# Delta rule: one activation table set for Ln and Exp, and the last norm's Sqrt written as Ln and Exp

### What is the reference?

```python
def l2_norm(t):
    return t * lax.rsqrt(jnp.sum(t * t, axis=-1, keepdims=True) + EPS)

def gdn_scan(q, k, v, g, beta, s0):
    ...
    gcum = jnp.cumsum(g, axis=-1)
    decay = jnp.exp(jnp.where(incl, gcum[..., :, None] - gcum[..., None, :], -jnp.inf))
    k_beta = k * beta[..., None]
    a_strict = jnp.where(strict, jnp.einsum('bhcik,bhcjk->bhcij', k_beta, k) * decay, 0.0)
    sol = lax.linalg.triangular_solve(a_strict, rhs, left_side=True, lower=True, unit_diagonal=True)
    ...
    def step(S, inp):
        v_new = ui - jnp.einsum('bhqk,bhkv->bhqv', wi, S)
        o = jnp.einsum('bhqk,bhkv->bhqv', qd, S) + jnp.einsum('bhqs,bhsv->bhqv', ai, v_new)
        S = S * dec[..., None, None] + jnp.einsum('bhsk,bhsv->bhkv', ke, v_new)
        return S, o
    ...

def gdn_out_norm(o, z, w):
    bsz, L = o.shape[:2]
    o = o * lax.rsqrt(jnp.mean(o * o, axis=-1, keepdims=True) + EPS) * w.astype(jnp.float32)
    return o.reshape(bsz, L, GDN_WIDTH) * jax.nn.silu(z.astype(jnp.float32))
```

### What does the change do?

The scalar engine's queue of `gdn` opens with a load of the table set `natural_log_exp_and_others`, which holds both Ln and Exp. `root_o` computes the root's inverse as exp(-0.5 ln(var)) on ScalarE in two activations with a drain between, where it took Sqrt; the reciprocals that VectorE took of that Sqrt are gone, with their drains, and each `normalise` waits for its own part.

```diff
--- before.py
+++ after.py
@@ -9,6 +9,8 @@
 ACT = mybir.ActivationFunctionType
 ALU = mybir.AluOpType
 AX = mybir.AxisListType
+
+LN_EXP = "natural_log_exp_and_others"

 P = 128
 D = 2048
@@ -1488,7 +1490,7 @@
         ks_done, qs_done, r_ready, y_done, vp_ready, vn_ready = (
             two(n) for n in ("ks_done", "qs_done", "r_ready", "y_done", "vp_ready", "vn_ready"))
         ds_done, av_done, s_ready, oq_done, o_done = (two(n) for n in ("ds_done", "av_done", "s_ready", "oq_done", "o_done"))
-        o_zeroed, osq_ready, var_ready, std_ready, o_normed = (ph.sem(n) for n in ("o_zeroed", "osq_ready", "var_ready", "std_ready", "o_normed"))
+        o_zeroed, osq_ready, var_ready, rms_ready, o_normed = (ph.sem(n) for n in ("o_zeroed", "osq_ready", "var_ready", "rms_ready", "o_normed"))
         sd_ready = two("sd_ready")
         stored = ph.sem("stored")

@@ -1821,6 +1823,7 @@

             @block.scalar
             def _(act):
+                act.preload_act_table_set(LN_EXP)
                 act.wait_ge(eps_ready, 1)

                 def take(e):
@@ -1945,7 +1948,9 @@
                 def root_o(i, first, last):
                     act.wait_ge(var_ready, i * LCH + last)
                     part = var[:, first * HG:last * HG]
-                    act.activation(part, part, ACT.Sqrt).then_inc(std_ready, last - first)
+                    act.activation(part, part, ACT.Ln)
+                    act.drain()
+                    act.activation(part, part, ACT.Exp, scale=-0.5).then_inc(rms_ready, last - first)

                 def at_middle(i, t, v):

@@ -2161,14 +2166,9 @@
                     part = var[:, first * HG:last * HG]
                     dve.tensor_scalar(part, part, 1.0 / P, EPS, ALU.mult, ALU.add).then_inc(var_ready, last - first)

-                def reciprocals(i, first, last):
-                    dve.wait_ge(std_ready, i * LCH + last)
-                    part = var[:, first * HG:last * HG]
-                    dve.reciprocal(part, part)
-                    dve.drain()
-
-                def normalise(n):
+                def normalise(i, n):
                     c = ENDS[n]
+                    dve.wait_ge(rms_ready, i * LCH + n + 1)
                     dve.tensor_tensor(per_head(o[:, c, :]), per_head(o[:, c, :]), bc(var[:, n * HG:(n + 1) * HG], P, 2), ALU.mult).then_inc(o_normed, 1)

                 for d in range(2):
@@ -2209,9 +2209,8 @@
                         if i and (t, v) == (1, 5):
                             variance(i - 1, 0, LCH)
                         if i and (t, v) == (2, 1):
-                            reciprocals(i - 1, 0, LCH)
                             for n in range(LCH):
-                                normalise(n)
+                                normalise(i - 1, n)
                         if i + 1 < NG:
                             for n in CTX_SHIFTS.get((t, v), ()):
                                 shift_ctx(i + 1, n)
@@ -2240,10 +2239,8 @@
                 for n in range(2, LCH):
                     sum_last(n)
                 scaled_last(2)
-                for first in (0, 2):
-                    reciprocals(NG - 1, first, first + 2)
-                    normalise(first)
-                    normalise(first + 1)
+                for n in range(LCH):
+                    normalise(NG - 1, n)
                 for e in last_items:
                     take(e)

```

### Where does the old version spend its time?

The page is one execution under the profiler, slowest core; times in us unless marked ns, Lnnn a source line. Parts: engine busy times, 40 slices in busy tenths (PEclk is TensorE's granted clock), DMA queues, the critical chain, the costliest instruction groups (busy, mean ns, idle before and its releaser), DMA issues.

```text
span 3404.2 us, 52504 instructions
## 1 busy us (share of the span) xinstructions
PE 3266.5 (96%) x21470; PEld 2671.2 (78%) x21470; DVE 1687.9 (50%) x2820; ACT 1488.1 (44%) x2424; POOL 296.4 (9%) x311
## 2 busy tenths in 40 slices
PE   8999999999988989898899999999999999999999
PEld 5778888888877878786677777887877877788787
DVE  4655665666534656556554444334344444533432
ACT  4362442344346575333565554223246655532211
POOL 0000320130003423001000000000000000000010
PEclk9999999999999999899999999999999999999999
DMA  9922434434730102423322223234422222233242
GB/s 360 368 74 82 123 89 142 131 99 146 232 107 22 46 27 84 142 95 122 93 84 80 80 86 103 95 97 139 140 90 75 80 86 80 81 106 98 87 151 85
DMA packets 141519, 383.29 MB, mean 113 GB/s; under 512 B 15296, under 2 KB 23616, under 8 KB 141280
## 3 DMA queue, kind: packets, MB, share of 16 engines
q1 hardware_dynamic: 132880, 349.91, 31.6%
q0 software_dynamic: 8400, 30.02, 2.7%
HBM read 350.31 MB, written 29.56 MB: 112 GB/s over the span
## 4 chain that ended last, share of the span: by engine, by line
PE 55%; DVE 2%; ACT 1%; issue 1%; DVEq 0%; DMA 0%; POOL 0%; ACTq 0%
PE lay_acc L2592 42%; PE lay_acc L2629 3%; PE lay_sA L2709 1%; PE lay_sB L2629 1%; PE lay_sA L2629 1%; PE lay_ob L2727 1%; PE lay_tb L2688 1%; PE lay_om L2592 1%; PE lay_om L2737 0%; DVEq L3081 0%; PE lay_om L2609 0%; PE lay_nb L2670 0%; PE lay_sA L2609 0%; DVE all_x_sb L3082 0%; PE lay_sB L2609 0%
## 5 line engine op out<-in xcount | busy, mean ns | idle before, releaser
L2592 PE MATMUL lay_acc<-lay_u_hi,lay_whi 128*128 128x512 f32 x2144 | 852.4, 398 | 9.2 <-ACT lay_sq_hi L2835 9.2
L2592 PE MATMUL lay_acc<-lay_u_hi,lay_wlo 128*128 128x512 f32 x2144 | 838.9, 391 | 0.0
L2592 PE MATMUL lay_acc<-lay_u_lo,lay_whi 128*128 128x512 f32 x2144 | 837.9, 391 | 0.0
L3025 DVE TENSOR_TENSOR lay_wlo<-all_x_sb,lay_whi 128x1024 fp32r<-128x1024 f32 x320 | 399.9, 1251 | 481.5 <-ACT lay_whi L2809 480.7
L2809 ACT ACTIVATE lay_whi<-all_x_sb 128x1024 fp32r<-128x1024 f32 x320 | 337.2, 1056 | 580.4 <-PE lay_acc L2592 407.1
L2592 PEld LDWEIGHTS lay_acc<-lay_u_hi,lay_whi 128*128 128x128 f32 x2144 | 404.8, 189 | 106.4 <-ACT lay_sq_hi L2835 10.0
L2592 PEld LDWEIGHTS lay_acc<-lay_u_hi,lay_wlo 128*128 128x128 f32 x2144 | 404.5, 189 | 86.6
L2592 PEld LDWEIGHTS lay_acc<-lay_u_lo,lay_whi 128*128 128x128 f32 x2144 | 405.4, 189 | 81.7
L924 PE MATMUL proj_lat<-proj_u_hi,proj_whi 128*128 128x512 f32 x816 | 333.3, 408 | 1.1 <-DVE proj_wlo L1176 1.1
L924 PE MATMUL proj_lat<-proj_u_hi,proj_wlo 128*128 128x512 f32 x816 | 320.4, 393 | 0.0
L924 PE MATMUL proj_lat<-proj_u_lo,proj_whi 128*128 128x512 f32 x816 | 320.3, 392 | 0.0
(11 more groups left out here) (510 smaller groups left out, 5292.6 us busy)
## 6 DMA issues: line engine op xcount, KB each, us to landing
all_x_sb<-units_dram SPq DMA_DIRECT2D x288, 512.0 KB, 3.5
tokens_unit_stage<-in_units_dram SPq DMA_DIRECT2D x212, 256.0 KB, 2.7
front_stage<-in_w_ada_dram SPq DMA_DIRECT2D x64, 512.0 KB, 7.7
front_stage<-in_w_kv_dram SPq DMA_DIRECT2D x32, 512.0 KB, 6.3
tokens_kv_out<-in_w_ada_dram SPq DMA_DIRECT2D x64, 256.0 KB, 3.3
all_x_sb<-out_units_dram SPq DMA_DIRECT2D x32, 512.0 KB, 3.5
all_x_sb<-scr_arow SPq DMA_DIRECT2D x32, 256.0 KB, 4.6
all_x_sb<-in_xT_dram SPq DMA_DIRECT2D x4, 1536.0 KB, 10.1
```

The lines of the kernel that those rows point to most:

```text
L2592: mm = pe.matmul(bank_of(t)[:], w[:, i % SLOTS, k, :], u[:, kt, :], start=(kt == n == 0), stop=(kt == KT - 1 and n == 2))
L3025: dve.tensor_tensor(wlo[:, g % SLOTS, :, :], stage[:, g % DEEP, :, :], whi[:, g % SLOTS, :, :].bitcast(F32), ALU.subtract)\
```

### What were the times without the change?

| | |
|---|---|
| median time of 3 runs | 3409.47 us (3409.19 to 3409.76) |
| span of the profiled execution | 3404.2 us |
| TensorE busy, share of the span | 96% |
| VectorE busy | 50% |
| ScalarE busy | 44% |
| table loads on ScalarE in `gdn` (L1847 1, L1849 4, L1851 2, L1901 1, L1910 1, L1925 5, L1948 1) | 15, mean 1283 ns each |
| table loads by L2962, L2964, L2967, L2969 in `layers` | 4, mean 1283 ns each |
| longest wait of TensorE's L2609 for VectorE's L3222 | 12.5 us |

### Did it help?

The kernel now needs 0.77% less time.

The changed kernel takes 3383.77 us (3382.35 to 3387.12, 5 runs) where the kernel before took 3409.47 us (3408.01 to 3417.56, 5 runs beside it): a ratio of 0.9923, with a 95% interval of 0.9911 to 0.9935, so 22 to 30 us less and 25.7 us by the medians. The forecast was 3394 us with a range from 3388 to 3402.

The account below looks back on a forecast made before the run. It took ScalarE to bind two delta-rule stretches while TensorE idles. Terms 11 + 2 + 0.4 + 3.8 = 17 us, less 2 us, gave 3394 us, 8 times in 10 between 3388 and 3402.

Parts of the forecast that it names:

- 5 + 6 + 2 + 0.4: Delta rule: 5 and 6 us from its two stretches, 2 us from three loads at norms, 0.4 us at the tail.
- 2 us off: Whole sum: 2 us deducted for time that the masks on VectorE and TensorE's own work give back.
- the term of the layers: Opening of the layers: TensorE waits 12.5 us for a serial chain with four loads; 3 x 1.28 = 3.8 us come back.
- two stretches of the delta rule: Ln and Exp of k and q norms, once per head group: six loads each, 5 and 6 us of TensorE idle back.
- Two loads at the norm of the context's keys and the one ahead of the Sqrt: Delta rule: two loads ahead of the context's norm, one ahead of the Sqrt holding up a copy; 2 us together.
- The tail of the delta rule: End of the delta rule: the reciprocal goes, an Exp comes, the first pair is scaled earlier; 0.4 us.
- the chain's wait: Opening of the layers: TensorE's 12.5 us wait; three loads end it, the third in a VectorE wait with 1.31 us left.

### Why was the prediction right in its direction and too small?

The main cause of the 25.7 us is table loads of 1.28 us that leave ScalarE's queue in two stages: the delta rule, where ScalarE binds, and the opening of the layers behind it, which the diff doesn't touch. With the delta rule's part alone (the layers given their old table set back) the kernel took 3389.82 us, 17.7 us less than the kernel before beside it; with the layers' part alone (the kernel before, with the joint set loaded at the end of its delta rule) 3400.46 us, 7.0 us less.

The prediction was 3394 us, 15.5 us less than before, in a range from 3388 to 3402; measured were 3383.77 us, 25.7 us less.

The step that failed is the choice of the time that comes back. The prediction went by TensorE's idle time alone: 5 + 6 + 2 + 0.4 = 13.4 us for the delta rule. From the whole it took 2 us off, for time that VectorE's masks and TensorE's own work would give back. TensorE's own work did the opposite. In the delta rule its idle time fell by 10.29 us, near the 11.4 us left of these terms, and on top of that the same 7220 matmuls took 6.65 us less, at a mean granted clock of 0.97 where it had been 0.95. That is no chance of one pair of traces: the two executions with all 15 loads have 321.1 and 320.0 us of matmuls and 45.5 and 45.8 us of idle time there, and the four without the loads for Ln and Exp have 314.4 to 316.1 and 35.2 to 36.8 us. The second step that failed is the term of the layers: 3.8 us were forecast for four loads, and the part is worth 7.0 us by a run of its own, most of it at two further loads that the prediction did not count. Point by point:

- That ScalarE binds in two stretches of the delta rule, once per head group, was right. TensorE's waits for ScalarE's copies fell from 12.6 to 2.5 us, and the two stretches shrank from 28 and 30 us to 21.9 and 23.3 us. The prediction gave them 5 and 6 us, out of an idle time of 5.9 and 6.9 us; they were worth 6.1 and 6.7. That these lie so near is in part luck: only 4.4 and 4.6 us of idle time came back, and 1.7 and 2.1 us came from matmuls that ran at a granted clock of 1.00 in place of 0.94.
- Two loads at the norm of the context's keys and the one ahead of the Sqrt: predicted 2 us for the three. The step with the context's two became 2.8 us shorter in the traces, 1.3 us of it idle time and the rest the clock, which fell to 0.82 there before. With the layers' part alone, which keeps these two loads, the clock stayed at 1.00 in that step and it was only 1.3 us longer than in the changed kernel. The Sqrt's gave nothing that shows: the step that held its load took 30.55 us before and 30.61 us after, between the same two transpositions on VectorE, and with Sqrt and reciprocals put back the kernel took 3382.97 us, against 3383.77 us without them.
- The tail of the delta rule, without the reciprocal and with the first pair scaled earlier: predicted 0.4 us, 0.7 us by the traces.
- That the set stays loaded into the layers, and that loads there fall out, was right, and it is most of what the diff doesn't show. The size was wrong both ways. The count stopped at four loads; two more, at the first norm of the first layer, were gone, since no other set is asked for before them. And of the four, three were said to end the chain's wait, for 3.8 us; the opening's chain became 1.1 us shorter. Of the two loads ahead of ScalarE's first root some 1.5 us were on the path, since VectorE then needs a product of TensorE that was done only 1.4 us before that root. The load ahead of the second root held up nothing even before: VectorE came to that root 1.3 us after it was ready.
- The two loads that the prediction missed were the dear ones: 5.4 us from there to the first attention product. TensorE waited 0.62 + 3.05 us for this norm before and 0.79 us after, 2.9 us less. And behind the wait of before the clock fell to its lower level: the matmuls took 0.63 us instead of 0.39 to 0.40, and the tenth of the projection began 5.3 us after the wait's end instead of 2.9 us, 2.4 us more. With these two loads put back (and one more that they needed, which TensorE felt by 1.04 us) the kernel took 3387.88 us, and the waits and the slow matmuls were back. With the delta rule's part alone, which also has the two loads, the same part was 3.6 us longer than in the changed kernel, so their price lies between 3.6 and 5.4 us in these traces.
- The remaining 2.4 us of the two traces lie in the layers behind the attention's first product, where no instruction changed; TensorE's idle time there is the same (25.5 us), and its matmuls took 2.3 us less. 1.6 us of it is one place, the output projection of the second layer, where TensorE waited 2.79 us for VectorE in both traces and ran behind that at a granted clock of 0.89 before and 1.00 after. The prediction had no such term. What decides it was not found out.

By parts, the sum of the prediction was 13.4 - 2 for the delta rule and 3.8 for the layers, 15.2 us; the traces have 16.9, 6.5 (1.1 + 5.4) and 2.4. The range ended at 3388 us, 21.5 us below the kernel before. At their full length the loads that the prediction had counted come to 19 x 1.283 = 24.4 us, and with the two at the first norm to 21 x 1.283 = 26.9 us, a little over the 25.7 us measured. A range that reached to the count of all 21 would have held the result; one that reached to the 19 would have missed it by 1.3 us.

The Trainium skill's page "ScalarE: Activation LUTs", in its section "Table sets: the hidden batching unit", says that one set holds both exp and ln, so that a Ln and an Exp behind it need one load. The trace agrees, once that set is asked for by name: 1 load in the delta rule after, where there were 15 before, one of them for the Sqrt. The same page, under "What ACT_TABLE_LOAD costs", gives 1283 ns for the load and about 1380 ns for a drain with it, 2.66 us a switch. The load's 1283 ns is in every row here, but the activation behind it starts at once (one load began at 1227.49 us and took 1.28 us, and the next activation began at 1228.78 us), so a switch in this kernel is 1.3 us of ScalarE's queue; the measurement decides.

### What carries over to other kernels?

Count table loads in the whole trace, not in the function that you edit: the set that a stage leaves behind is the one that the next stage starts with, and one load in an idle moment took six out of a stage further on. For each load ask what comes last once it is gone. In a queue that binds, six loads of 7.7 us were worth 6.1 and 6.7 us; on a serial chain of three engines four loads of 5.1 us were worth 1.1 us; and ahead of a wait of TensorE two loads of 2.6 us were worth 3.6 to 5.4 us, since the clock fell behind the wait. Idle time of TensorE is not all that can come back: where its waits shorten, the granted clock can rise, and its own matmuls get shorter, here by 6.65 of the 16.9 us of the delta rule. So neither the idle time of a stretch nor the sum of the loads removed in it bounds what it gives, and a range should reach at least to the full count of the loads in the whole trace.

### What was not expected of the hardware?

- A wait of TensorE of 2.8 us ended in two ways. In front of the output projection of the second layer TensorE waited 2.79 us in the kernel before and in the kernel after. Behind it the stretch took 10.3 us at a granted clock of 0.89 in the one and 8.7 us at 1.00 in the other. These are the stretches of before, after, and the kernel with the layers' part alone:

```profile
3222.30:3232.60 10.30, 10.30 (x43) 8.40 (x42) 4.10 (x7) 0.66 (x2) 0.00 (x0) 0.89 0.15 51
```

```profile
3200.90:3209.60 8.70, 8.70 (x40) 7.19 (x39) 4.06 (x7) 0.66 (x3) 0.00 (x0) 1.00 0.20 60
```

```profile
3219.80:3228.50 8.70, 8.70 (x40) 7.18 (x40) 4.11 (x7) 0.68 (x3) 0.00 (x0) 1.00 0.19 60
```

- The stretch between the same instructions was the long one in three of the six profiled executions (before, the delta rule's part alone, the first norm's loads put back) and the short one in the other three. The three with the long one are the three that have the first norm's two loads, some 1600 us earlier. Six executions are too few to say whether that is more than chance.
